# The remainder of each weight unit is written over its loaded tile, and the slot's next load waits for the unit's matmuls

### Which function is being tuned?

```python
def reference(x, ...):
    for i in range(2):
        h = rms_norm(x, attn_norm[i])
        x = x + (fox_mixer(h, ...) if i == 0 else swa_mixer(h, ...))
        h = rms_norm(x, ffn_norm[i])
        x = x + conv_glu_ffn(h, ffn_w_up[i], ffn_conv_w[i], ffn_conv_b[i], ffn_w_down[i])
    return x

def conv_glu_ffn(h, w_up, conv_w, conv_b, w_down):
    gate, up = jnp.split(h @ w_up, 2, axis=-1)
    gate = causal_depthwise_conv(gate, conv_w, conv_b)
    return (jax.nn.silu(gate) * up) @ w_down

# both mixers: q, k, v = projections of h, q and k normed per head; softmax of q k^T with
# forgetting (FoX) or with a 128-token window, RoPE and sinks (SWA); then @ w_out
```

### What does the change do?

`wlo` of a slot no longer has a place of its own: it lies at the address of `raw` of the same slot. VectorE reads `raw` and writes `wlo` over it, in the same instruction as before. Since TensorE now reads that memory until the unit's matmuls are done, SyncE waits for `unit_done` of the unit that last used the slot, where it waited for `lo_ready` of it. The loads, the conversions and the matmuls are otherwise the same, in the same order. The 16 KB of each partition that the four `wlo` buffers took are not used for anything else.

```diff
@@ -109,9 +109,10 @@
         xT = sb("xT", [P, KT, T])
         hs = sb("hs", [P, KT, 2, T], F32R)
+        raw_at = place[0]
         raw = [sb(f"raw{s}", [P, UNIT]) for s in range(RAW)]
         whi = [sb(f"whi{s}", [P, UNIT], F32R) for s in range(RAW)]
-        wlo = [sb(f"wlo{s}", [P, UNIT], F32R) for s in range(RAW)]
+        wlo = [sb(f"wlo{s}", [P, UNIT], F32R, at=raw_at + 4 * UNIT * s) for s in range(RAW)]
@@ -455,7 +456,7 @@
                 n = src.shape[1]
                 if not isinstance(u, int) or u >= RAW:
-                    sp.wait_ge(lo_ready, u - RAW + 1)
+                    sp.wait_ge(unit_done, u - RAW + 1)
                 sp.dma_start(raw[slot][:, :].rearrange("p (k c) -> p k c", k=n), src)\
                     .then_inc(w_land[slot], 16)
```

### What did one profiled run look like?

One profiled execution on the slowest core, in us unless ns is written; L12 is line 12 of the kernel. 1 busy time (PEld: TensorE's weight loads), 2 busy tenths in 40 slices (PEclk: granted clock), 3 DMA queues, 4 the chain that ended last, 5 costly groups with the idle time before them and its releaser, 6 DMA issues.

```text
span 2241.1 us, 34164 instructions
## 1 busy us (share of the span) xinstructions
PE 2209.1 (99%) x12728; PEld 1911.7 (85%) x12728; DVE 1362.8 (61%) x1628; ACT 1040.4 (46%) x1334; POOL 3.9 (0%) x9
## 2 busy tenths in 40 slices
PE   8999999999999999999999998999999999999998
PEld 6888888888888888888888886888888888888887
DVE  7455545666666666755555675667666766664443
ACT  5545444544444444444444664444444444443332
POOL 0000000000000000000000000000000000000000
PEclk9999999999999999999999999999999999999999
DMA  6555554565656666555555432565666565655553
GB/s 207 159 141 151 151 143 150 185 182 178 195 179 191 184 188 186 185 190 186 184 185 185 149 117 82 164 183 181 189 185 187 178 195 181 189 186 186 187 187 131
DMA packets 255678, 388.97 MB, mean 174 GB/s; under 512 B 12876, under 2 KB 118252, under 8 KB 255596
## 3 DMA queue, kind: packets, MB, share of 16 engines
q1 hardware_dynamic: 254960, 387.58, 55.9%
q10 hardware_dynamic: 636, 0.28, 0.0%
HBM read 385.71 MB, written 2.10 MB: 173 GB/s over the span
## 4 chain that ended last, share of the span: by engine, by line
PE 97%; DVE 2%; ACT 1%; issue 0%; DMA 0%; SPq 0%; ACTq 0%; DVEq 0%
PE ps L1069 57%; PE ps L1071 29%; PE ps L1096 2%; PE ps L1098 1%; PE ps L1099 1%; PE ps L1175 1%; PE ps L1263 1%; PE ps L1225 1%; PE ps L1259 1%; DVE wlo L774 0%; ACT whi L541 0%; PE ps L1234 0%; PE ps L1264 0%; PE ps L1242 0%; DVE hs L801 0%
## 5 line engine op out<-in xcount | busy, mean ns | idle before, releaser
L1069 PE MATMUL ps<-hs,whi 128*128 128x512 f32 x3632 | 1295.7, 401 | 5.2 <-DVE hs L801 3.9
L1071 PE MATMUL ps<-hs,wlo 128*128 128x256 f32 x3632 | 1008.5, 281 | 0.0
L1069 PEld LDWEIGHTS ps<-hs,whi 128*128 128x128 f32 x3632 | 680.3, 188 | 168.3 <-issue 7.7
L780 DVE TENSOR_TENSOR wlo<-raw,whi 128x1024 fp32r<-128x1024 f32 x440 | 533.6, 1223 | 408.6 <-ACT whi L548 408.4
L548 ACT ACTIVATE whi<-raw 128x1024 fp32r<-128x1024 f32 x440 | 463.5, 1059 | 612.0 <-PE ps L1071 526.3
L1071 PEld LDWEIGHTS ps<-hs,wlo 128*128 128x128 f32 x3632 | 686.8, 189 | 8.1 <-issue 2.6
L774 DVE TENSOR_TENSOR wlo<-raw,whi 128x1024 fp32r<-128x1024 f32 x290 | 354.3, 1224 | 357.3 <-ACT whi L541 356.8
L1069 PE MATMUL ps<-gs,whi 128*128 128x512 f32 x1408 | 496.9, 397 | 0.0
L541 ACT ACTIVATE whi<-raw 128x1024 fp32r<-128x1024 f32 x290 | 306.2, 1058 | 343.1 <-PE ps L1071 267.5
L1071 PE MATMUL ps<-gs,wlo 128*128 128x256 f32 x1408 | 395.0, 281 | 0.0
L1069 PEld LDWEIGHTS ps<-gs,whi 128*128 128x128 f32 x1408 | 263.9, 188 | 64.6
(11 more groups left out here) (151 smaller groups left out, 1111.9 us busy)
## 6 DMA issues: line engine op xcount, KB each, us to landing
raw<-in_ffn_w_up SPq DMA_DIRECT2D x352, 512.0 KB, 4.2
raw<-in_ffn_w_down SPq DMA_DIRECT2D x176, 512.0 KB, 3.7
raw<-in_fox_w_in SPq DMA_DIRECT2D x98, 512.0 KB, 3.7
raw<-in_swa_w_in SPq DMA_DIRECT2D x40, 512.0 KB, 3.7
raw<-in_fox_w_out SPq DMA_DIRECT2D x32, 512.0 KB, 3.4
raw<-in_swa_w_out SPq DMA_DIRECT2D x32, 512.0 KB, 3.4
xin<-in_x SPq DMA_DIRECT2D x8, 256.0 KB, 5.3
out_x<-xin SPq DMA_DIRECT2D x8, 256.0 KB, 3.1
```

Of the source, the lines that this page charges most:

```text
L780: tt(wlo[slot][:, :], raw[slot][:, :], whi[slot][:, :].bitcast(F32), ALU.subtract).then_inc(lo_ready, 1)
L1069: hi = lambda: pe.matmul(ps[:, bank, :], whi[slot][:, c:c + P], moving.rearrange("p h t -> p (h t)"), start=first, stop=last)
L1071: lo = lambda: pe.matmul(ps[:, bank, 0:T], wlo[slot][:, c:c + P], moving[:, 0, :], start=False, stop=False)
```

### How fast was the old version?

| | us |
|---|---|
| time, median of 3 runs | 2242.6 (2240.79 to 2243.48) |
| the profiled execution's own time | 2242.88 |
| its span | 2241.1 |
| TensorE matmul busy | 2209.1 (99%) |
| VectorE busy | 1362.8 (61%) |
| ScalarE busy | 1040.4 (46%) |
| share of the chain that ended last: TensorE, VectorE, ScalarE | 97%, 2%, 1% |
| mean granted TensorE clock | 0.996 |

### What was expected?

The prediction took TensorE to bound the kernel (busy 99% of the span, 97% of the chain of waits). Its terms of 42, 27, 50 and 10 us gave 2242.6 + 129 = 2372 us; it said 2370, range 2315 to 2430.

### Faster or slower?

The kernel now needs 8.0% more time.

The changed kernel takes 2421.47 us (median of 4 runs, 2418.96 to 2426.34); the kernel before takes 2242.13 us beside it. The ratio is 1.0802, 95% interval 1.0788 to 1.0815: 8% slower, 179 us. The profiled execution spans 2424.6 us against 2241.1, 183.5 us more.

The account below looks back on a forecast made before the run.

Parts of the forecast that it names:

- plain stretches: Stretches without other work behind a conversion: load and conversions need 6.6 us of 8.5, 1.9 spare, so TensorE does not wait.
- The way out that the forecast named: Loads land near 3 us, attention matmuls give slack, TensorE never waits; time stays at 2242 us; within 0.2%: 4%.
- The FFN's up groups: FFN up, end of a group: next unit 1.4 us late, gate some 0.5 us; 22 groups, 42 us.
- the gate: FFN up: the gate's evacuation and taps add some 0.5 us in each of 22 groups.
- FoX: Attention stage: copy of transposed weights behind a conversion; transposes wait 2.3 us, next scores 1.1; 8 pairs, 27 us.
- SWA: Attention stage: chain with a hop between engines in every unit; 2 us in some 25 units, 50 us.
- Borders: Borders of stages: 10 us in all.
- The step that failed: Whole kernel: no matmul, conversion or byte is added, so what matters is whether TensorE waits; no size given for longer matmuls.

### Why the change made the kernel 8% slower, and how far the prediction saw it

**The main cause.** A slot's load now starts when TensorE has finished the old unit, where it started as soon as the remainder was made, and that very event is also the one at which ScalarE and VectorE stand ready to convert the new one. The load takes 3.7 us (median), and both engines take their work in program order, so a conversion, and all the evacuation, softmax and gating work placed behind it, comes up to 3.9 us later (at the end of one FFN group the load starts at 598.12 us and its conversion at 602.01). With only this wait moved and every buffer in its own place the kernel took 2419.96 us, like the changed kernel's 2421.47; with the changed load kept and the conversions placed one unit later in the two engines' programs it took 2297.63 us. The first shows that the later load is the whole loss of 179 us, the second that some 125 us of it come from how the waiting conversion blocks the work around it, nearly all of that outside the FFN's waits for remainders. Of the 183.5 us by which the profiled execution grew, 125.4 are time in which TensorE did nothing and 58.1 are matmuls that took longer.

**The mechanism, forecast rightly.** The forecast said that plain stretches hold, since load and conversions need 6.6 us and the slot is due three units, 8.5 us, after its old unit's end, and that the loss comes where other work stands behind a conversion. The trace shows both: TensorE waits for a remainder of an FFN loop only 40 times in 440 conversions, and its other waits are for work of the attention and at the borders of stages. The way out that the forecast named, loads near 3 us and followers that stay within the 8.5 us, did not come: the loads landed after 3.4 to 3.7 us, and the followers were late all the same.

**The FFN's up groups, sized too high.** The forecast was 1.4 us at the end and 0.5 us at the gate of each of 22 groups, 42 us. The waits for remainders are 13.2 and 14.5 us in the two up stages, and 2.2 and 2.3 us for their last groups, which fall into the down stages: 32 us. The end of a group costs 1.2 us on average within the stage, the gate 0.2 to 0.5 us, and not in every group. The up stages did grow by 46 us together, from 498 to 521 us each, but that this is near 42 is chance: it holds 3.4 us a stage of waiting for the residual at its start, and 6.2 and 5.3 us of longer matmuls.

**FoX, sized too high.** The forecast was 2.3 us a pair for the transposes behind the copy, and 1.1 for the scores, 27 us. The transposes wait 17.2 us in 8 pairs, 2.15 each, as forecast; the scores wait 2.5 us in all, where 9 were forecast. TensorE's idle time grew by 26 us in this stretch, but 4.6 of them are a wait at the start of the output projection, a border.

**SWA, right in size, partly by luck.** The forecast was 50 us from a chain with a hop between engines in every unit, some 25 times 2 us, a guess that no row carried. TensorE's waits for SWA's attention work grew by 49 us and came some two dozen times: 43 us of idle time more in the SWA stage (3.2 of them at its border) and 10 in its output projection, where the last groups' attention runs on. The largest part is one wait a group for the normed softmax weights (33.4 us in 8 waits, 6.4 in 2 before).

**Borders and the down stage.** The borders of stages were put at 10 us; the waits there grew by 14 us (6.4 for the residual at the start of the up stages, 4.6 at FoX's output projection, 3.2 at the start of SWA). Not in the sum at all were the group ends of FFN 0's down stage, where the residual and the norm stand behind a conversion: three of them cost 7.7 us.

In this order (up groups, FoX, SWA, borders, down stage) the terms were 42, 27, 50, 10 and 0 us, and the waits 32, 20, 49, 14 and 8, together 123 of the 125.4 us. That the sum of 129 us was so close is partly luck: two terms too high by 17 us made up for 12 us too few in two others.

**The step that failed: that TensorE's matmuls themselves cost nothing more.** The forecast added up waits alone. Missing was a term for the clock. The same 12728 matmuls took 2267.2 us in place of 2209.1. The mean granted clock is 0.975 for 0.996; with levels of 2.4 and 1.2 GHz that is 2 x 0.025 x 2424.6 = 121 us at the lower level, where it was 2 x 0.004 x 2241.1 = 18. Not all of that time costs something, since TensorE stands idle in part of it: laid over its matmuls in the two traces, the lower level covers 106 us of them, against 16 before, and at half speed those 90 us more are some 45 us lost of the 58. The missing 58 us are more than the 51 us by which the time lies above the 2370 forecast. That it is still inside the range, just under the upper bound of 2430, is owed to the range's width and not to a term for the clock. The timeline of TensorE in the changed kernel's SWA stage shows one such case (start, length, in brackets the wait before it):

```profile
1392.74 0.40 PE L1070 MATMUL ps<-hs,whi 128*128 128x512 f32 x1
1392.97 0.28 PE L1072 MATMUL ps<-hs,wlo 128*128 128x256 f32 x1
1396.77 0.82 PE L1235 MATMUL ps<-ident,prs 128*128 128x128 f32 x4 [3.52 <-DVE prs L938]
...
1398.03 0.63 PE L1070 MATMUL ps<-hs,whi 128*128 128x512 f32 x1
1398.45 0.41 PE L1072 MATMUL ps<-hs,wlo 128*128 128x256 f32 x1
...
1401.27 0.28 PE L1072 MATMUL ps<-hs,wlo 128*128 128x256 f32 x1
1401.39 0.39 PE L1070 MATMUL ps<-hs,whi 128*128 128x512 f32 x1
```

After a wait of 3.5 us the same matmuls take 0.63 and 0.41 us for 0.40 and 0.28, and are back at their old length by 1401.27. That the wait brings this on was tested: with throwaway matmuls in eight such waits the time fell from 2421.47 to 2410.63 us and the SWA stage's granted clock rose from 0.89 to 0.95. The Trainium skill, "TensorE: Matmul & The Clock Gate", section "HAM oscillation — how this bites in real kernels", describes the same pattern, a wait for data after which the next burst starts at the low clock, and prices it at the throttled time x (1 - 1.2/2.4). By that rule the 103 us would cost some 52 us, an estimate; this case's traces show 45, because the rule counts the idle part too. The remaining 13 us were not traced one by one; the first matmul after a wait is recorded longer at the full clock as well (0.50 us at 610.52 us in FFN up, 0.40 us for its kind elsewhere), and the profile lists 88 waits of TensorE where it listed 19 before.

**What stays open.** That waits bring the low clock was tested in SWA alone, not in FoX or the down stage. In the FFN the cause, the gating sequence behind a late conversion, is read from the chain of waits and not isolated by a run that changes that sequence alone. Moving the conversions one unit later left 16 of 23 us in each up stage, and the waits for remainders there as they were (13.2 and 13.0 us, for 13.2 and 14.5). Whether six slots of two buffers, which would fit in the same memory as four of three, win back the whole loss was not tried.

### What carries over to other kernels?

Sharing a buffer between a load's target and the last consumer's operand cost no time by its address here, but it moves the load's start to the last consumer's end: count the load's full latency from there, and put that on every in-order engine whose program waits for it, not only on the data's own deadline. A wait that stands in front of unrelated work in an in-order program delays that work too; placing the wait one unit later gave back 125 of 179 us here without an earlier load. When a change brings waits to TensorE, add to them what the matmuls around them cost at the low clock: here some 45 us, and 58.1 us of longer matmuls in all, came with 125.4 us of waiting. And when a sum of terms fits, compare the terms too: here errors of 17 and 12 us cancelled.

### What did the runs show of the hardware that was not expected?

- TensorE's clock fell to its half level around waits of 2 to 7 us in attention (granted clock 0.89 in the SWA stage, 0.97 in FoX) and of 2.2 to 2.7 us in the down stage (0.98). In the FFN up stages (1.00) it did so only at the start, behind the 3.4 us wait for the residual, and never in the 16 and 20 waits for remainders of 1.5 us at most (13.2 and 14.5 us in all). The length of a wait does not decide it alone: in FoX two waits of 2.1 and 2.2 us, near 80 and 126 us, brought no fall, and two falls, near 206 and 254 us, came 2 to 3 us after waits of 1.2 and 0.5 us only.
- More matmuls made the kernel faster: 56 discarded ones, 0.39 us each, placed in eight waits, saved 11 us. The SWA stage, whose six waits were then 2.0 us at most, went from 0.89 to 0.95 of the clock; the output projection, whose two were still up to 5.2 us, from 0.90 to 0.91.
- VectorE writing its result over its own source took 1223 ns, as it did with a separate target, and loads of `in_ffn_w_up` landed in 3.7 us with the shared buffer and with separate ones at the same wait.
